# Expert choice by a threshold from sorted lists merged during the output projection, slots by counting and one-hot products

### What does this kernel compute?

```python
def expert_choice_ffn(h, w_router, w_gate, w_up, w_down):
    b, t, _ = h.shape
    cap = EC_CAPACITY * t // N_EXPERTS            # 128
    aff = jax.nn.softmax((h @ w_router).astype(F32), axis=-1)
    gates, idx = lax.top_k(jnp.swapaxes(aff, 1, 2), cap)
    bidx = jnp.arange(b)[:, None, None]
    xs = h[bidx, idx]
    hid = jax.nn.silu(jnp.einsum('becd,edf->becf', xs, w_gate)) * jnp.einsum('becd,edf->becf', xs, w_up)
    ys = jnp.einsum('becf,efd->becd', hid, w_down) * gates[..., None].astype(h.dtype)
    return jnp.zeros_like(h).at[bidx, idx].add(ys.astype(h.dtype))
```

### What was edited?

Output projection: the transposes of the normed rows and of the probabilities move between the products of the next tile; the low part of the mixed tokens is made by GpSimd from the second tile on; ScalarE's exponential moves ahead of its square root. The probabilities stay as 128 tokens by 8 tiles by 16 experts, and their transposes go to four groups of 16 partitions. From the sixth tile on VectorE sorts these lists of 128 and merges pairs of them, keeping the larger half.

Selection: two more sorts and the merges give each expert's 128th largest value, the threshold. Tokens above it and tokens equal to it are flagged, products with a triangle of ones count them into slots, and the slot is split into two digits. One-hot tables of the digits are multiplied (128 small products), which puts token number and gate into the slot's place; one more product and a masked sum unpack them.

```diff
+class Lists:
+    def sort(self, a, b):
+        v, w, s = self.nc.vector, self.work[32 * a:32 * b, :], self.sorted[32 * a:32 * b, :]
+        for i in range(CAP // 8):
+            best = s[:, 8 * i:8 * i + 8]
+            self.step(v.max(best, w))
+            if i + 1 < CAP // 8:
+                self.step(v.match_replace(w, best, w, -1.0))
+    def merge(self, dst, a, b):
+        a, b, dst = self.rows(a), self.rows(b), self.rows(dst)
+        self.step(self.nc.vector.tensor_copy(self.turned[a, :], self.sorted[b, :]))
+        self.step(self.nc.vector.tensor_tensor(self.work[dst, :], self.sorted[a, :], self.turned[a, ::-1], ALU.max))
 # project_out, TensorE
                         for n in range(2):
                             mm = nc.tensor.matmul(...)
+                    if k == 4 and t >= 2:
+                        turn_probs(t - 2)
+                    if k == 6 and t:
+                        turn_h2(t - 1)
                 mm.then_inc(s_mm, 1)
                 if t:
-                    route(t - 1)
-            route(XT - 1)
+                    logits(t - 1)
+            turn_probs(XT - 2)
+            turn_h2(XT - 1)
+            logits(XT - 1)
             turn_probs(XT - 1)
 # project_out, ScalarE
             for t in range(XT):
+                if t + 1 < XT:
+                    keep_high(t + 1)
                 if t:
                     keep_turned(t - 1)
-                if t + 1 < XT:
-                    keep_high(t + 1)
...
                 nc.scalar.activation(junk, x1[:, t % 2, :], ACT.Square, ...)
+                if t:
+                    route(t - 1)
                 act.wait_ge(s_ss, t + 1)
                 nc.scalar.activation(st[:, 2:3], st[:, 1:2], ACT.Sqrt).then_inc(s_rt, 1)
-                if t:
-                    route(t - 1)
 # project_out, GpSimd
+            for t in range(1, XT):
+                pool.wait_ge(s_mh, t + 1)
+                nc.gpsimd.tensor_tensor(mix_low[:, :, t * P:(t + 1) * P], mixT[:, :, t * P:(t + 1) * P],
+                                        mix_high[:, t % 2].bitcast(F32), ALU.subtract).then_inc(s_ml, 1)
 # project_out, VectorE
+            QUADRANT = (0, 1, 2, 3, 2, 3, 2, 3)
+            def sort_some(t):
+                if t == 5:
+                    lists.sort(0, 4)
+                elif t == 6:
+                    lists.merge(0, 0, 1)
+                    lists.merge(1, 2, 3)
+                    lists.sort(0, 3)
+                elif t == 7:
+                    lists.sort(3, 4)
+                    lists.merge(0, 0, 1)
+                    lists.merge(1, 3, 2)
             for t in range(XT):
                 b = t % 2
-                if t + 1 < XT:
-                    keep_low(t + 1)
+                sort_some(t)
                 dve.wait_ge(s_mm, t + 1)
...
 # experts, TensorE
+            def choose():
+                pe.wait_ge(s_thr, 1)
+                nc.tensor.transpose(ps[:, 0, 0:NE], thresholds[0:NE, :], core.k("ident")[0:NE, 0:NE]).then_inc(s_tt, 1)
...
+                nc.tensor.matmul(flat, t_("tri"), flags[:].rearrange("p g t e -> p (g t e)"), start=True, stop=False)
+                for t in range(1, XT):
+                    for g in range(2):
+                        nc.tensor.matmul(count[:, g, t:, :], core.k("ones"), ...)
...
+                for q in range(4):
+                    for t in range(XT):
+                        for r in range(4):
+                            n = NE * t + 4 * q + r
+                            mm = nc.tensor.matmul(ps[32 * r:32 * r + 16, 2, 16 * q:16 * q + 16], low_is[:, n, :],
+                                                  marks[:, :, n, :], ...)
+                mm.then_inc(s_ls, 1)
+                pe.wait_ge(s_lk, 1)
+                nc.tensor.matmul(ps[:, 3, 0:256], t_("slot"), apart[:].rearrange("p r q g h -> p (r q g h)"), ...)
 # experts, VectorE
-            def top_k():
-                step = Serial(dve, s_topk)
-                affT = core.affT
-                for i in range(CAP // 8):
-                    b8, a8 = best[:, 8 * i:8 * i + 8], at[:, 8 * i:8 * i + 8]
-                    step(v.max(b8, affT))
-                    step(v.max_index(a8, b8, affT))
-                    step(v.match_replace(affT, b8, affT, -1.0))
+            def choose():
+                lists.sort(0, 4)
+                lists.merge(0, 0, 1)
+                lists.merge(1, 2, 3)
+                lists.sort(0, 2)
+                lists.merge(0, 0, 1)
+                step(v.tensor_reduce(lists.sorted[0:NE, 0:1], lists.work[0:NE, :], AX, ALU.min))
...
+                step(v.tensor_tensor(flags[:, 0], core.aff, least, ALU.is_gt))
+                step(v.tensor_tensor(flags[:, 1], core.aff, least, ALU.is_equal))
+                v.tensor_reduce(total[:], ...)                # then, behind the counts, six steps of [128, 128] or [128, 256]
+                step(v.tensor_tensor(high_is[:], ...))       # [128, 1024]
+                v.tensor_tensor(marks[:, 1], ...)            # [128, 1024]
+                step(v.tensor_tensor(marks[:, 0], ...))      # [128, 1024]
+                v.tensor_tensor(low_is[:], ...)              # [128, 2048]
...
```

More of the change, by code:

```diff
@@ L46 @@
 PCON = dict(ident=P, ones=P, ident64=GC, blk=P, tri128=2 * P, md=2 * GC, mdt=2 * GC, strict=2 * GC, sel=16)
+PPICK = dict(tri=P, slot=P, place=8, low=16, high=8, token=XT)
 PSWA = dict(smask=3 * KEYS, cos=XT * 32, sin=XT * 32)
@@ L62 @@
 PSWA_AT, PSWA_N = offsets(PSWA)
+PPICK_AT, PPICK_N = offsets(PPICK)
 class Core:
@@ L2092, in _, with __init__, rows, project_out @@
             act.wait_ge(s_cp, len(JOBS))
-def project_out(core, mixT, mix_low, w, w_low, wr, rows, affT, h2_dram):
+class Lists:
+    def __init__(self, nc, core, step):
+        row = core.late[:, 1, :]
+        self.nc, self.step = nc, step
+        self.work, self.sorted, self.turned = row[:, 256:384], row[:, 384:512], row[:, 512:640]
+    def rows(self, q):
+        return slice(32 * q, 32 * q + NE)
+    def sort(self, a, b):
[9 more added lines that the diff above has]
+        self.step(self.nc.vector.tensor_tensor(self.work[dst, :], self.sorted[a, :], self.turned[a, ::-1], ALU.max))
+def project_out(core, mixT, mix_low, w, w_low, wr, rows, h2_dram):
     nc, io, ps = core.nc, core.io, core.ps
@@ L2103, in project_out @@
     s_mm, s_x1, s_sq, s_ss, s_rt, s_dve, s_h2, s_tr, s_tk, s_lg, s_mx, s_ex, s_pr, s_pt, s_ak, s_br = (core.sem("out_" + n) for n in names)
-    s_mh, s_ml, s_wh, s_wld, s_wlp = (core.sem("out_" + n) for n in ("mix_high", "mix_low", "w_high", "w_low_dve", "w_low_pool"))
+    s_mh, s_ml0, s_ml, s_wh, s_wld, s_wlp = (core.sem("out_" + n) for n in (
+        "mix_high", "mix_low_first", "mix_low", "w_high", "w_low_dve", "w_low_pool"))
     with ExitStack() as ctx:
@@ L2163, in _ @@
                     pe.wait_ge(s_x1, t - 1)
-                pe.wait_ge(s_ml, t + 1)
+                if t == 0:
+                    pe.wait_ge(s_ml0, 1)
+                else:
+                    pe.wait_ge(s_ml, t)
                 for k in range(KD):
@@ L2227, in _, with largest, probs, keep_column @@
             step = Serial(dve, s_dve)
-            def softmax(t):
+            lists = Lists(nc, core, step)
+            def largest(t):
                 dve.wait_ge(s_lg, t + 1)
                 v.tensor_reduce(st[:, 5:6], ps[:, 6, 0:NE], AX, ALU.max, negate=True).then_inc(s_mx, 1)
+            def probs(t):
                 dve.wait_ge(s_ex, t + 1)
                 step(v.reciprocal(st[:, 7:8], st[:, 6:7]))
-                v.tensor_scalar(pr[:, t % 2, :], pr[:, t % 2, :], st[:, 7:8], None, ALU.mult).then_inc(s_pr, 1)
+                v.tensor_scalar(aff[:, t, :], aff[:, t, :], st[:, 7:8], None, ALU.mult).then_inc(s_pr, 1)
+            QUADRANT = (0, 1, 2, 3, 2, 3, 2, 3)
+            def keep_column(t):
                 dve.wait_ge(s_pt, t + 1)
[L2236 to L2243, removed]
+                v.tensor_copy(lists.work[lists.rows(QUADRANT[t]), :], ps[0:NE, 7, 0:P]).then_inc(s_ak, 1)
+                dve.wait_ge(s_ak, t + 1)
+            def sort_some(t):
[9 more added lines that the diff above has]
+                    lists.merge(1, 3, 2)
+            step(v.memset(lists.work[:], 0.0))
+            dve.wait_ge(s_mh, 1)
+            v.tensor_tensor(mix_low[:, :, 0:P], mixT[:, :, 0:P], mix_high[:, 0].bitcast(F32), ALU.subtract).then_inc(s_ml0, 1)
             for k in range(0, KD, 2):
@@ L2267, in _ @@
                 if t:
-                    softmax(t - 1)
-            softmax(XT - 1)
-            dve.wait_ge(s_ak, XT)
+                    keep_column(t - 1)
+            largest(XT - 1)
+            probs(XT - 1)
+            keep_column(XT - 1)
 def experts(core, h2_dram):
@@ L2284, in experts @@
     s_xs, s_xt, s_xh, s_xl = (core.sem("moe_x_" + n) for n in ("gathered", "turned", "high", "low"))
-    s_topk, s_sel, s_tr, s_end = (core.sem("topk_" + n) for n in ("steps", "chosen", "turned", "kept"))
```

(105 more changed lines are left out.)

26 lines of the change are left out of this document (15 added, 11 removed).

### What did one profiled run look like?

One profiled execution on the slowest core, in us unless ns is written; L12 is line 12 of the kernel. 1 busy time (PEld: TensorE's weight loads), 2 busy tenths in 40 slices (PEclk: granted clock), 3 DMA queues, 4 the chain that ended last, 5 costly groups with the idle time before them and its releaser, 6 DMA issues. The chain is left out here.

```text
span 2970.5 us, 42155 instructions
## 1 busy us (share of the span) xinstructions
PE 2607.8 (88%) x17230; PEld 2070.8 (70%) x17230; DVE 1863.1 (63%) x1806; ACT 1396.0 (47%) x1383; POOL 1404.6 (47%) x589
## 2 busy tenths in 40 slices
PE   2975978899799999899698962999999999999998
PEld 1653856588576777677576752887888888888886
DVE  5455556466132333323544456799999999999997
ACT  4353245354222222222343331776666676676664
POOL 2221258412222222332244003977777777777775
PEclk7987989899899999999899975999999999999999
DMA  5432000123311222221363233999999999999995
GB/s 209 137 121 88 29 1 1 37 61 111 126 62 68 72 72 72 74 88 44 130 232 118 93 149 137 378 373 376 370 375 374 374 376 371 377 370 371 376 373 195
DMA packets 102920, 576.42 MB, mean 194 GB/s; under 512 B 9973, under 2 KB 45941, under 8 KB 74618
## 3 DMA queue, kind: packets, MB, share of 16 engines
q1 hardware_dynamic: 95290, 537.70, 47.7%
q0 software_dynamic: 4608, 16.78, 2.3%
q10 hardware_dynamic: 2880, 19.92, 1.7%
HBM read 530.85 MB, written 43.52 MB: 193 GB/s over the span
## 5 line engine op out<-in xcount | busy, mean ns | idle before, releaser
L2490 DVE TENSOR_TENSOR moe_w_low<-moe_w,moe_w_high_sb 128x3072 fp32r<-128x3072 f32 x189 | 910.7, 4830 | 93.0 <-ACT moe_w_high_sb L2443 93.0
L2335 POOL TENSOR_TENSOR moe_w_low<-moe_w,moe_w_high_sb 128x1024 fp32r<-128x1024 f32 (+1 forms) x192 | 769.4, 4066 | 398.9 <-ACT moe_w_high_sb L2443 397.5
L2443 ACT CAST moe_w_high_sb<-moe_w 128x4096 fp32r<-128x4096 f32 x192 | 699.2, 3642 | 157.4 <-PE ps L2364 144.8
L2364 PE MATMUL ps<-moe_w_high_sb,moe_xT_high 128*128 128x512 f32 x1024 | 404.8, 395 | 24.0 <-POOL moe_w_low L2335 19.8
L2364 PE MATMUL ps<-moe_w_high_sb,moe_xT_low 128*128 128x512 f32 x1024 | 399.9, 391 | 0.0
L2364 PE MATMUL ps<-moe_w_low,moe_xT_high 128*128 128x512 f32 x1024 | 399.7, 390 | 0.0
L2364 PEld LDWEIGHTS ps<-moe_w_high_sb,moe_xT_high 128*128 128x128 f32 x1024 | 192.9, 188 | 72.8 <-POOL moe_w_low L2335 31.2
L2364 PEld LDWEIGHTS ps<-moe_w_high_sb,moe_xT_low 128*128 128x128 f32 x1024 | 192.8, 188 | 40.8
L2364 PEld LDWEIGHTS ps<-moe_w_low,moe_xT_high 128*128 128x128 f32 x1024 | 193.0, 188 | 38.8
L2364 PE MATMUL ps<-moe_w_high_sb,moe_hiddenT_high 128*128 128x512 f32 x512 | 203.7, 398 | 0.0
L2364 PE MATMUL ps<-moe_w_high_sb,moe_hiddenT_low 128*128 128x512 f32 x512 | 199.7, 390 | 0.0
(11 more groups left out here) (382 smaller groups left out, 5387.7 us busy)
## 6 DMA issues: line engine op xcount, KB each, us to landing
moe_w<-w_experts SPq DMA_DIRECT2D x192, 2048.0 KB, 9.8
late_w_sb<-w_ada SPq DMA_DIRECT2D x32, 512.0 KB, 4.7
gdns_tiles<-gdn_tiles ACTq DMA_DIRECT2D x16, 1024.0 KB, 5.8
gate_logits<-gain_and_affinities SPq DMA_DIRECT2D x48, 256.0 KB, 2.1
mix_w_branch<-w_mix SPq DMA_DIRECT2D x16, 768.0 KB, 6.9
mix_sigmoids<-gate_logits SPq DMA_DIRECT2D x16, 768.0 KB, 4.3
w_ada_sb<-w_ada SPq DMA_DIRECT2D x8, 1024.0 KB, 12.4
gdn_w_in<-w_cols SPq DMA_DIRECT2D x16, 512.0 KB, 4.2
```

What stands on the lines that cost most here:

```text
L2335: g.tensor_tensor(wl[j % RING][:, a:], w[j % RING][:, a:], wh[:, j % SPLIT, a:].bitcast(F32), ALU.subtract).then_inc(s_lop, 1)
L2364: mm = nc.tensor.matmul(out, lhs(a, k), rhs(b, k), start=(first and n == 0 and m == 0), stop=(last and n == len(ks) - 1 and m == 2))
L2443: nc.scalar.copy(wh[:, j % SPLIT, :], w[j % RING][:]).then_inc(s_hi, 1)
L2490: v.tensor_tensor(wl[j % RING][:, 0:DVE_COLS], w[j % RING][:, 0:DVE_COLS], wh[:, j % SPLIT, 0:DVE_COLS].bitcast(F32), ALU.subtract).then_i ...
```

### How fast was the old version?

| what | value |
|---|---|
| median of 3 executions | 2971.63 us (2966.91 to 2971.78) |
| profiled execution, own time | 2972.25 us |
| profiled execution, span | 2970.5 us |
| busy share of the span: TensorE, VectorE, ScalarE, GpSimd | 88%, 63%, 47%, 47% |
| selection, first MAX8 to the lists being kept | 1765.77 to 1828.77 us |
| first product of an expert | 1838.06 us |
| an expert in the steady stretch, DMA share 0.98 | about 69 us |

### What was predicted before the run?

The end of the output projection plus the selection was taken to count, the rest shifting as a block. Projection 5 us lost, selection 0: 2972 + 5 = 2977, minus a little for the clock: 2976 us, 8 in 10 between 2961 and 2989.

### Faster or slower?

New time over old: 1.0058, so slower.

The changed kernel takes 2987.22 us (median of 4 executions, 2985.82 to 2988.30) against 2970.49 us (4 executions, 2966.91 to 2971.78): 16.7 us more. The ratio is 1.0058, with a 95% interval of 1.0041 to 1.0075. The forecast of 2976 us had the direction, and the time lies in its range, but it had 5 us of loss where 16.7 came.

A forecast was written before the change was run, and what follows sets the result against it.

The forecast's parts named there:

- A tile of the projection takes 14.3 us while VectorE keeps up: Output projection: transposes between products and the low part on GpSimd cut a tile from 16.92 to about 14.3 us.
- the gain up to the fifth tile: Output projection: 2.7 us saved for each of four tiles, 11 us in all.
- A sort of 16 rounds takes 11 us: VectorE in the projection: 0.69 us a round on 128 elements, so 11 us for 16 rounds.
- The sorts do not fit into the tiles, and the last tile ends 16 us late: Projection from the sixth tile: three sorts, merges and 10 us VectorE rounds exceed 14.3 us; about 16 us later than old pace.
- The old pace: Output projection before the change: a tile takes 16.92 us, 4.44 of it TensorE's gap between the products of two tiles.
- The selection stays at 63 us: Selection: 63 us before with the transposes and 63 us after, net 0.
- Two sorts with the merges: Selection after the change: two sorts with merges take 24 us.
- The 128 small products: Selection: 18 us, the weakest term; 0.07 us each at full clock gives 9 us, twice that at the low clock.
- the counting products: Selection: the products that count tokens into slots take 7 us.
- the steps behind them to the one-hot tables: Selection: small and one-hot VectorE steps take 8 us.
- the unpacking: Selection: unpacking after the tiny products takes 4 us.
- The way to a faster time: Tiny and counting products at full clock, sorts within waiting time: some 14 us off, ending at 2963 us; faster 0.25.

### Why the forecast of a small loss was right in direction and short by two thirds

The main cause of the measured 16.7 us loss is the work that the change put on VectorE inside the output projection: three sorts with their merges lengthened that stretch by 26.7 us. With the new order of the projection alone (no sorts in it, and the old selection) it took 134.3 us and the kernel 2958.45 us; with the sorts it took 161.0 us and the kernel 2987.22 us; before the change it took 146.2 us. So the new order gave 11.9 us, the sorts took 26.7, and the selection added 1.9. The selection would have been shorter but for GpSimd: 15.1 of its 64.9 us were VectorE waiting for GpSimd's subtractions.

- **A tile of the projection takes 14.3 us while VectorE keeps up.** It took 14.36 us. But the gain up to the fifth tile, given as 11 us, was 8.3: from the residual row of the first tile to that of the fifth it was 64.1 us before and 55.8 after. The first two of those four intervals were already short before (14.9 and 15.4 us), and four of 16.92 us had been counted (after the change the first was short too, 12.7 us). The 14.36 us hold a part that nobody had priced: with GpSimd's subtraction moved away from VectorE's last addition, a tile took 13.8 us. The clock did what the forecast hoped for here: the granted clock was 1.00 (2.4 GHz) over such a tile, and 0.90 before.
- **A sort of 16 rounds takes 11 us.** It took 11.1 (1701.2 to 1712.3 us), with MAX8 at 0.295 us and MATCH_REPLACE8 at 0.276 us on 128 values; the estimate from the 1,024-value operations was 0.28 and 0.26.
- **The sorts do not fit into the tiles, and the last tile ends 16 us late.** The mechanism was right and the size off: from the residual row of the fifth tile to the end of the projection were 64.7 us before and 87.7 after, 23.0 more. The three intervals with a sort took 69.4 us after: three rounds of VectorE of 10.0 us and three sorts of 11.0 us, as forecast, 2.3 us of merges, and 4.1 us that were not in the forecast. GpSimd's new subtraction runs beside VectorE's last addition, which took 3.3 us instead of 1.2 in two of these rounds, and here VectorE is the limit. Two smaller terms were missed as well. The old pace is not 16.92 us for all tiles: the same three intervals took 48.2 us before and not 50.8, as the last is 14.2 us. And the end of the projection, behind the last residual row, grew from 16.5 to 18.2 us; with the new order and no sorts it is as long (18.3 us), so it comes from the order. The three terms are 8.5 us for the 7.0 missing, as the forecast's 16 us were some 1.5 more than its own terms give (30 + 33 us and the merges, less 50.8). With GpSimd's part moved behind that addition, the projection fell by 3.9 us and the kernel by 5.5; only 2.1 us of this came from the tiles with sorts, as in one of them the wait passed to a copy of the merge (2.26 us instead of 0.21).

The timeline before the change, for the first and the last interval of the old pace (starts of the residual row of the first two and the last two tiles):

```profile
1635.88 1.22 DVE L2256 TENSOR_TENSOR branch_gdn<-ps,mod_rows_sb 128x1024 f32<-128x1024 f32 x1 [0.67 <-PE ps L2171]
...
1650.78 1.22 DVE L2256 TENSOR_TENSOR branch_gdn<-ps,mod_rows_sb 128x1024 f32<-128x1024 f32 x1
...
1733.98 1.22 DVE L2256 TENSOR_TENSOR branch_gdn<-ps,mod_rows_sb 128x1024 f32<-128x1024 f32 x1
...
1748.18 1.20 DVE L2256 TENSOR_TENSOR branch_gdn<-ps,mod_rows_sb 128x1024 f32<-128x1024 f32 x1
```

- **The selection stays at 63 us.** It took 64.9, but by luck: two errors cancelled. Two sorts with the merges were put at 24 us and took 38.9 (1778.03 to 1816.95 us), 15.1 of it holds. The 128 small products were put at 18 us and took 4.9. The other terms came out near: the counting products 7.6 us against 7, the steps behind them to the one-hot tables 7.8 against 8, the unpacking 3.4 against 4. No hold by GpSimd was in the forecast at all.
- **The way to a faster time: tiny products at full clock, and sorts that fit into waiting time.** The products were fast, but at a granted clock of 0.50, so not by this way. The sorts found waiting time for 8.6 us of 35.3 us of sorting and merging; the other 26.7 us lengthened the projection.

Of the 11.7 us between the two losses, about 2.7 lie in the gain up to the fifth tile, 7.0 behind it and 1.9 in the selection. Two steps failed. The old pace was taken from one tile and used for all eight, which counted some 5 us of gain too many. And the list of what competes with VectorE was short: its own instructions were priced well, and the instructions of GpSimd that can stop it were left out, 4.1 us in the tiles with sorts and 15.1 us in the selection, where the products that were priced too high hid them. The profile before had shown the sign, in the groups by line (mean ns behind the busy time):

```profile
L2246 DVE TENSOR_TENSOR out_w_low<-out_w_sb,out_w_high 128x1024 fp32r<-128x1024 f32 x4 | 10.7, 2725 | 0.5 <-ACT out_w_high L2201 0.5
```

In this weight split ahead of the first tile, where both engines subtract at once, VectorE's operation took a mean of 2.7 us; the first of the four, ahead of GpSimd's start, took 1.22 us. The Trainium skill, SBUF — State Buffer, section "Who interferes with whom", states the rule that a VectorE instruction with two SBUF inputs contends with a GpSimd instruction that reads SBUF; the traces agree with it by 8.87 us against 0.28 for one and the same maximum over 16x128.

What the runs settle on the selection: the hold falls on the next VectorE instruction that has both inputs in SBUF or copies within it, and does not belong to one line. With the merges through PSUM the kernel gained 9.2 us (10.7 in the selection, of the 15.1 of holds), and the copy of the threshold then took 5.43 us for 0.21. With that copy reading PSUM too, nothing was gained (2973.54 us) and a digit step waited 4.4 us. With GpSimd's work delayed until the thresholds were there, nothing was gained either (2986.74 us): two digit steps took 8.25 and 8.71 us.

What they settle on hiding the sorts: about a quarter was hidden, and sorting early did not pay. In a kernel without the holds of the additions and of the merges in the selection, all sorting was moved into the selection: the projection took 131.1 us instead of 157.2, the selection 72.4 instead of 54.7, and the kernel 2963.89 us instead of about 2973. The 17.7 us in the selection are mainly two sorts more with a merge (22.8 us) less the 5.4 us hold of the threshold copy, as the subtractions of GpSimd now lie beside sort operations. The early way needs three sorts for what one pass over all four groups does in two, and that sort of 11 us is more than the 8.4 us between the two ways. So this run does not show that two early sorts would lose; that was not tried.

Still open: with all sorting in the selection the two stretches are 5.7 us shorter than before the change, and the median is 8.7 us shorter than that of the kernel before on the same chip; 2.0 of the other 3 us are the distance of the profiled execution (2965.93 us) from its median, and the last one was not located. A selection with the old rounds and no merges at all behind a projection without any hold was not tried.

### What carries over to other kernels?

Work moved ahead onto an engine is free only in the idle time that this engine has within a round, not in that of the engine which waits for it: here VectorE was idle for 6.3 us of a 14.4 us tile, at most 2.3 of it in one piece, was given 11 to 12 us more in each of three tiles, and hid 8.6 of these 35.3 us. Take the pace of the old kernel from all its rounds: the first, second and last were 1.5 to 2.7 us shorter than the one in the middle. Before adding VectorE work beside GpSimd, list which operations read two SBUF tensors or copy within SBUF, and check each against the long GpSimd instructions that run at that time; making one operation immune only passes the wait to the next, unless the stretch behind it has no such operation until GpSimd is done. A change that joins a good part (the new order, 13.0 us faster by itself) with a bad one should be timed in parts.

### What did the runs show of the hardware?

- One GpSimd subtraction over 128x4096 takes 8.8 us and stops VectorE for as long: a 16x128 maximum or 128x128 digit step with both inputs in SBUF took up to 8.87 us for 0.28, and a copy within SBUF or a TENSOR_SCALAR on it 6.68 and 8.71 us for 0.22 and 0.23. MAX8, MATCH_REPLACE8, TENSOR_REDUCE, and maxima, comparisons and copies with one side in PSUM were not stopped beside the same subtraction.
- GpSimd loses too: its 128x1024 subtraction took 2.76 us where it ran beside VectorE's two-input operations, and 2.39 us behind them.
- 128 FP32 products of 128x16 weights with 16 columns, spread over four groups of output partitions, took 4.9 us together, a gap of 2.4 us included, at a granted clock of 0.50, the lower of the two levels (1.2 GHz): 0.04 us each, less than the 0.07 us of 64x64 products at the full clock.
- An operation's fixed part counts at this size: MAX8 takes 1.22 us on 1,024 values and 0.29 us on 128, so eight times fewer values cost a quarter and not an eighth.
